# Recurrence of a hybrid encoder: loads of head 1 spread over four units, clamps one level later, the last gathering between the two running sums

### What does this kernel compute?

```python
def forget_gates(z, lb):
    f = lb + (1.0 - lb) * jax.nn.sigmoid(z)
    log_f = jnp.log(jnp.maximum(f, F_MIN))          # the clamp
    k = (1.0 - lb) * jax.nn.sigmoid(-z)
    return k, log_f

def step(S, inp):                                   # one chunk of one head
    qc, kc, vc, gc = inp
    b = jnp.cumsum(gc, axis=2)                      # the running sum
    o_inter = jnp.einsum('bhtk,bhkv->bhtv', qc * jnp.exp(b), S)
    diff = jnp.where(tri[:, :, None], b[:, :, :, None, :] - b[:, :, None, :, :], NEG_BIG)
    a = jnp.einsum('bhtk,bhsk,bhtsk->bhts', qc, kc, jnp.exp(diff))
    o = o_inter + jnp.einsum('bhts,bhsv->bhtv', a, vc)
    b_last = b[:, :, -1]
    S = jnp.exp(b_last)[..., None] * S + jnp.einsum('bhsk,bhsv->bhkv', kc * jnp.exp(b_last[:, :, None] - b), vc)
    return S, o

o = scan_forward(q, k_f, v, g_f) + flip(scan_forward(flip(q), flip(k_b), flip(v), flip(g_b)))
```

### Which lines change?

Three things in the recurrence. The four transfers that load head 1 (two of keys, queries, values) are no longer issued together behind the store of unit 2, but one each behind the stores of units 1 to 4. The clamps of the next head follow the gatherings of levels r = 4 and 5 instead of r = 3 and 4, and its logarithms the exponential of r = 6 instead of r = 5. VectorE's order at the end of a head is running sum of direction 0, last gathering, running sum of direction 1, instead of both sums and then the gathering.

```diff
--- before.py
+++ after.py
@@ -949,18 +949,20 @@
         with nc.Block() as block:
             @block.sync
             def _(sp):
-                def load_head(p):
+                def load_head(p, parts=range(4)):
                     w = p % 2
                     if p >= 2:
                         sp.wait_ge(w_ready, (p - 1) * R)
                         sp.wait_ge(o_mm, (p - 1) * NG)
                     rows = slice(p * P, (p + 1) * P)
-                    for d in range(2):
+                    for d in sorted({0, 1} & set(parts)):
                         sp.dma_start(k[w][:, d], hT[(d + 1) * HGW + p * P:(d + 1) * HGW + (p + 1) * P, :])\
                           .then_inc(k_in[w], 16)
-                    sp.dma_start(qT[w], hT[rows, :]).then_inc(q_in[w], 16)
-                    sp.dma_start(v[w], h[:, COL_I + p * P:COL_I + (p + 1) * P].rearrange("(t p) c -> p t c", p=P))\
-                      .then_inc(v_in[w], 16)
+                    if 2 in parts:
+                        sp.dma_start(qT[w], hT[rows, :]).then_inc(q_in[w], 16)
+                    if 3 in parts:
+                        sp.dma_start(v[w], h[:, COL_I + p * P:COL_I + (p + 1) * P].rearrange("(t p) c -> p t c", p=P))\
+                          .then_inc(v_in[w], 16)
 
                 def load_block(n):
 
@@ -1011,8 +1013,8 @@
                         for n in blocks[5:]:
                             load_block(n)
                     store_unit(i)
-                    if i == 2:
-                        load_head(1)
+                    if 1 <= i <= 4:
+                        load_head(1, (i - 1,))
                 store_head(HG_HEADS - 1)
                 for u in range(2):
                     sp.wait_ge(f_stored[u], 16 * (U // 2))
@@ -1211,7 +1213,7 @@
                         exp(hd, r)
                         if r == 3 and hd + 1 < HG_HEADS:
                             gates(hd + 1, 1 - w)
-                        if r == 5 and hd + 1 < HG_HEADS:
+                        if r == 6 and hd + 1 < HG_HEADS:
                             logarithms(hd + 1)
                         if r == 2:
                             copy_keys(hd, 1)
@@ -1297,13 +1299,12 @@
                     dve.wait_ge(z_done, p * 2 + d + 1)
                     clamp(d, SETUP + PER + (p - 1) * 2 + d + 1)
 
-                def run_sums(p):
-                    for d in range(2):
-                        dve.wait_ge(ln_done, p * 2 + d + 1)
-                        for c in range(NT):
-                            last = nc.vector.tensor_tensor_scan(E[:, d, c, 1:P + 1], lf[:, d, c * P:(c + 1) * P],
-                                                                f[:, d, c * P:(c + 1) * P], 0.0, ALU.add, ALU.add)
-                        last.then_inc(scanned, 1)
+                def run_sums(p, d):
+                    dve.wait_ge(ln_done, p * 2 + d + 1)
+                    for c in range(NT):
+                        last = nc.vector.tensor_tensor_scan(E[:, d, c, 1:P + 1], lf[:, d, c * P:(c + 1) * P],
+                                                            f[:, d, c * P:(c + 1) * P], 0.0, ALU.add, ALU.add)
+                    last.then_inc(scanned, 1)
 
                 def head(hd, w):
                     def differences(r):
@@ -1380,16 +1381,19 @@
                             states()
                         if r >= 3:
                             gather(r - 2)
-                        if r in (3, 4) and hd + 1 < HG_HEADS:
-                            prepare(hd + 1, r - 3)
+                        if r in (4, 5) and hd + 1 < HG_HEADS:
+                            prepare(hd + 1, r - 4)
                     if hd + 1 < HG_HEADS:
                         dve.wait_ge(pool_d, (hd + 1) * R)
-                        run_sums(hd + 1)
+                        run_sums(hd + 1, 0)
                     gather(R - 2)
+                    if hd + 1 < HG_HEADS:
+                        run_sums(hd + 1, 1)
 
                 prepare_first()
                 masks()
-                run_sums(0)
+                for d in range(2):
+                    run_sums(0, d)
                 for hd in range(HG_HEADS):
                     head(hd, hd % 2)
```

### What did one profiled run look like?

How to read it: one execution, slowest core, us unless ns; L and a number is a source line. 1 busy time by engine, 2 the same in 40 slices (tenths; PEclk the granted TensorE clock), 3 DMA queues, 4 the chain that set the end, 5 groups by cost and what they waited for, 6 DMA issues and landing times.

```text
span 2806.5 us, 44574 instructions
## 1 busy us (share of the span) xinstructions
PE 2675.0 (95%) x18224; PEld 2143.6 (76%) x18224; DVE 1828.3 (65%) x2297; ACT 1411.5 (50%) x1781; POOL 561.3 (20%) x492
## 2 busy tenths in 40 slices
PE   7999999989999979993999999999999999999998
PEld 5788888877888858882777777777777777777776
DVE  6212231768999766656776776677677677677788
ACT  2211221866556243331565566566566566556665
POOL 2001030004454334321001010110011001111334
PEclk9999999999999989995999999999999999999999
DMA  6478875666665464326688788778788788878984
GB/s 232 159 198 236 256 261 137 166 225 217 215 238 195 167 220 132 119 103 229 241 304 294 273 296 316 270 288 305 276 303 292 291 292 305 305 276 315 371 309 153
DMA packets 237452, 686.26 MB, mean 245 GB/s; under 512 B 18729, under 2 KB 65208, under 8 KB 232128
## 3 DMA queue, kind: packets, MB, share of 16 engines
q1 hardware_dynamic: 219904, 627.96, 63.3%
q0 software_dynamic: 17344, 55.44, 7.3%
HBM read 577.46 MB, written 105.88 MB: 243 GB/s over the span
## 4 chain that ended last, share of the span: by engine, by line
PE 49%; DMA 1%; POOL 1%; DVE 1%; issue 1%; ACT 0%; POOLq 0%; DVEq 0%; ACTq 0%
PE moe_strip L2465 11%; PE moe_down L2480 4%; PE moe_down L2481 4%; PE moe_down L2482 4%; PE moe_up L2480 4%; PE moe_gate L2480 4%; PE moe_gate L2482 4%; PE moe_gate L2481 4%; PE moe_up L2481 4%; PE moe_up L2482 4%; PE moe_up L2406 1%; PE moe_turn L2440 0%; POOL moe_minus_mean L2292 0%; DMA out<-moe_norm_x 0%; DMA y<-moe_out_p,moe_at_out 0%
## 5 line engine op out<-in xcount | busy, mean ns | idle before, releaser
L2673 DVE TENSOR_TENSOR pieces_low<-pieces_raw,moe_high 128x1024 fp32r<-128x1024 f32 x768 | 893.5, 1219 | 354.7 <-PE moe_strip L2465 344.3
L2565 ACT ACTIVATE moe_high<-pieces_raw 128x1024 fp32r<-128x1024 f32 x768 | 769.3, 1052 | 362.0 <-PE moe_up L2482 197.2
L2465 PE MATMUL moe_strip<-pieces_raw,moe_xT_p 128*32 128x256 f32 x4096 | 230.2, 383 | 1.0 <-ACT moe_xT_p L2577 1.0
L2465 PEld LDWEIGHTS moe_strip<-pieces_raw,moe_xT_p 128*32 128x32 f32 x4096 | 130.4, 111 | 96.6 <-issue 13.7
L2480 PE MATMUL moe_gate<-moe_high,moe_xT 128*128 128x512 f32 x512 | 202.3, 395 | 1.9 <-DVE pieces_low L2673 1.9
L2480 PE MATMUL moe_up<-moe_high,moe_xT 128*128 128x512 f32 x512 | 203.0, 396 | 1.2 <-DVE pieces_low L2673 1.2
L2480 PE MATMUL moe_down<-moe_high,moe_hdn 128*128 128x512 f32 x512 | 202.5, 395 | 0.0
L1030 POOL TENSOR_TENSOR hg_W<-hg_E 128x640 f32<-128x640 f32 (+1 forms) x92 | 165.8, 1829 | 179.2 <-DVE hg_E L1304 83.7
L2482 PE MATMUL moe_gate<-pieces_low,moe_xT 128*128 128x512 f32 x512 | 199.7, 390 | 0.0
L2481 PE MATMUL moe_up<-moe_high,moe_xT 128*128 128x512 f32 x512 | 199.6, 390 | 0.0
L2481 PE MATMUL moe_down<-moe_high,moe_hdn 128*128 128x512 f32 x512 | 199.5, 390 | 0.0
(11 more groups left out here) (365 smaller groups left out, 5747.4 us busy)
## 6 DMA issues: line engine op xcount, KB each, us to landing
pieces_raw<-in_w_gate_e SPq DMA_DIRECT2D x128, 1024.0 KB, 5.3
pieces_raw<-in_w_up_e SPq DMA_DIRECT2D x128, 1024.0 KB, 7.3
pieces_raw<-in_w_down_e SPq DMA_DIRECT2D x128, 1024.0 KB, 5.0
bias_fx<-xs SPq DMA_DIRECT2D x40, 1024.0 KB, 5.3
fr_raw<-in_w_in SPq DMA_DIRECT2D x16, 1024.0 KB, 9.2
ws<-fr_late_split SPq DMA_DIRECT2D x32, 512.0 KB, 4.8
bias_fw<-ws SPq DMA_DIRECT2D x32, 512.0 KB, 8.2
mo_gates<-h SPq DMA_DIRECT2D x20, 512.0 KB, 4.5
```

The lines of the kernel that those rows point to most:

```text
L2465: last = nc.tensor.matmul(strip_ps[j * CP:(j + 1) * CP, kind, :], x, raw[g % RAW][:, k * D + j * STRIP:k * D + (j + 1) * STRIP], start=sta ...
L2565: nc.scalar.activation(high[:, g % HI, cols], raw[g % RAW][:, cols], ACT.Copy).then_inc(hi_done, 1)
L2673: nc.vector.tensor_tensor(low[g % RAW][:, cols], raw[g % RAW][:, cols], high[:, g % HI, cols].bitcast(F32), ALU.subtract).then_inc(lo_done, 1)
```

### What were the times without the change?

| | |
|---|---|
| median of 3 runs | 2809.39 us (2809.33 to 2813.06) |
| profiled execution | 2808.32 us, span 2806.5 us |
| PE busy in the span | 2675.0 us (95%) |
| DVE / ACT / POOL busy | 65% / 50% / 20% |
| scans L1304 | first at 640.0 us, last at 898.4 us |
| background product L1061 to L1063 | 614.8 to 981.1 us |

### Did it help?

The edit hardly moved the run time (+0.17%).

| | before | changed |
|---|---|---|
| median of 20 runs each | 2810.16 us (2804.12 to 2814.31) | 2814.53 us (2810.30 to 2821.05) |
| ratio, 95% interval | | 1.0017 (1.0010 to 1.0024) |
| profiled execution | 2808.32 us, span 2806.5 us | 2818.72 us, span 2816.9 us |
| first to last matmul of the background product (first of its three lines) | 614.8 to 980.7: 365.9 us | 615.6 to 990.5: 374.9 us |

The changed kernel is slower by 0.17%, about 5 us. The recurrence carries the difference: in the two profiled executions the background product takes 9.0 us more, of 10.4 us in the span. The profiled execution of the changed kernel lies 4 us above its median, so the times of many runs say how much was lost, and the trace where it was lost.

What follows compares the result with a forecast made beforehand. In the recurrence TensorE was taken to have work ready nearly everywhere, so only its waits count. The terms -4 - 2 + 5.7 us sum to about nothing: 2809.0 us predicted, range 2803.0 to 2815.0.

Steps and rivals of the forecast that it cites:

- the spread loads: Head 0, tile 5 wait: about 6 us removed, less later waits for VectorE's first weights and states, counted as minus 4 us.
- the later clamps: Levels of the recurrence: clamps moved behind the gathering that TensorE waited 2.0 us for, counted as minus 2 us.
- the gathering between the sums: Ends of heads: VectorE waits for last pair products, next head starts later; plus 2.5, 0.5 and 2.7 us, saved waits included.

### Why was the prediction wrong, and where it was right?

The forecast was no change, as a sum of three terms for the parts of the change: minus 4 us for the spread loads, minus 2 us for the later clamps, plus 5.7 us for the gathering between the sums. Measured was 1.0017 (1.0010 to 1.0024), 2814.53 us against 2810.16 us: within the stated range of times, but slower by more than the measurement is uncertain. The loss comes from the third part. The gathering alone, put into the kernel before, took 2814.58 us, 1.0024 (1.0013 to 1.0035); the changed kernel with the gathering put back took 2809.08 us, 0.9999 (0.9990 to 1.0009). What failed are the two gains that were to pay for it: this last kernel has the loads and the clamps changed, and the minus 6 us forecast for the two would be a ratio of 0.9979.

In what follows the background product is the work that TensorE does between its own products; its time, from first to last matmul, was 365.9 us before and 374.9 us in the changed kernel. The states are the sums that VectorE carries from chunk to chunk, and TensorE waits for VectorE to take its products into them.

**The gathering: right in kind, and in size partly by luck.** The prediction said that VectorE would wait for the last pair products ahead of the second sum, and that the next head would start later. The trace has a wait of 2.61 us there, and from the first sum to the first weights of the next head 13.6, 11.8 and 13.9 us at the three changes of head, where it was 11.1, 11.2 and 11.1 us. That is 2.5, 0.6 and 2.7 us later, where up to 3.4 us were forecast. The prediction split the 8.49 us of the two sums into halves; in fact each takes 3.25 us by itself, and the second was longer before because a subtraction on GpSimd ran beside it, which now falls into VectorE's wait. With the gathering alone the background product took 371.2 us instead of 365.9 us, plus 5.3 us, against the 5.7 us of the sum. But the sum charged all of this to the three changes of head, and TensorE's waits there grew by 2.4 us only: 2.3 us more to turn the next head's keys and 2.3 to 2.4 us more for the states, less the 2.3 us that it waited ahead of the output products, which are saved, as foreseen. The rest came as other waits and, in one of two executions, as a stretch at half clock of 1.8 us, for which the sum had no term. How the loss divides between later work and half clock is not settled: with work for TensorE put ahead of the states, so that it waited at most 0.85 us there, the gathering still cost 4.6 us in the medians of two kernels, 2808.93 and 2804.37 us.

**The loads: a step that failed.** In the kernel before TensorE waited 4.27 us for a tile of the background product, issued behind four loads of head 1, and ran at half clock behind the wait. The prediction put the end of both at 6 us and took 2 us off for waits for VectorE's first weights and states. The wait did end, and the granted clock there rose from 0.84 to 1.00, but with this part alone the background product took 366.1 us instead of 365.9 us, and the time did not change, 0.9995 (0.9985 to 1.0004). TensorE comes 6 us earlier to the first head's keys, yet VectorE comes no earlier to the states: its running sums end 33.7 us behind the first matmul in both kernels. TensorE now waits 0.22 us for the weights and 2.68 us for the states, and the half clock behind that wait costs 1.8 us. So 4.7 us of the 6 us went, where the prediction had priced this at 2 us. What is left, 1.4 us in head 0, is less than two executions of one kernel differed by elsewhere (364.8 and 367.5 us), and head 1 lost 1.6 us in this one behind a wait of 2.02 us for VectorE, where the pair products ran at half clock, 4.10 us instead of 2.47 us. The interval of this run alone just reaches the forecast of minus 4 us (0.9986); the waits in its trace, and the 0.9999 with loads and clamps together, speak against it. Here the end of a wait of the fullest engine was worth only as much as the engine next behind it was ahead.

**The clamps: the other step that failed.** TensorE waited 2.0 us for VectorE in a level of head 1, and the prediction let that wait vanish because the clamps would stand behind, not ahead of, the gathering that ended it. But the clamps of the two directions stand in two successive levels. When both move one level on, those of the first direction come to stand where those of the second stood, and the next level gets clamps as well. These are VectorE's lines ahead of the gathering (L1343) that ended TensorE's wait, in the kernel before and then, with the level behind it, with the clamps alone changed:

```profile
779.37 0.82 DVE L1278 TENSOR_SCALAR hg_lf<-hg_f 128x1280 f32<-128x1280 f32 x1
780.23 0.83 DVE L1280 TENSOR_SCALAR hg_f<-hg_f 128x1280 f32<-128x1280 f32 x1
...
787.78 1.65 DVE L1343 COPY_PREDICATED bias_table<-hg_mask,hg_l 128x512 f32<-128x512 uint8 x3
```

```profile
777.15 0.81 DVE L1278 TENSOR_SCALAR hg_lf<-hg_f 128x1280 f32<-128x1280 f32 x1
778.00 0.83 DVE L1280 TENSOR_SCALAR hg_f<-hg_f 128x1280 f32<-128x1280 f32 x1
...
785.54 1.65 DVE L1343 COPY_PREDICATED bias_table<-hg_mask,hg_l 128x512 f32<-128x512 uint8 x3
...
787.09 0.82 DVE L1278 TENSOR_SCALAR hg_lf<-hg_f 128x1280 f32<-128x1280 f32 x1
787.94 0.83 DVE L1280 TENSOR_SCALAR hg_f<-hg_f 128x1280 f32<-128x1280 f32 x1
```

With this part alone the wait measured 2.02 us, and the time was 1.0006 (0.9997 to 1.0016), which leaves no room for the gain of 2 us (0.9993). The place that the first direction's clamps left had cost nothing: there they had filled time in which VectorE had to wait for ScalarE's exponential anyway. These are VectorE's lines around it in the kernel before and in the changed kernel:

```profile
767.30 1.77 DVE L1278 TENSOR_SCALAR hg_lf<-hg_f 128x1280 f32<-128x1280 f32 x1
769.11 1.87 DVE L1280 TENSOR_SCALAR hg_f<-hg_f 128x1280 f32<-128x1280 f32 x1
...
772.71 1.49 DVE L1319 TENSOR_TENSOR hg_W<-hg_W,hg_qT 128x1280 f32<-128x1280 f32 x1 [0.99 <-ACT hg_W L1200]
```

```profile
776.23 1.49 DVE L1320 TENSOR_TENSOR hg_W<-hg_W,hg_qT 128x1280 f32<-128x1280 f32 x1 [3.64 <-ACT hg_W L1202]
```

The two clamp instructions stood in a gap that is now 3.64 us of idling instead of 0.99 us. In all seven executions with the later clamps TensorE paid 1.6 to 2 us more in head 1: three have a second wait of 1.97 to 1.99 us in the next level, the other four ran at half clock behind the first wait and had no second one. Without the later clamps there is one wait of 2.0 us and no second (four executions, one of them with half clock behind it).

**The clock.** In the changed kernel a granted clock of 0.91 to 0.94 was read around each of the four waits for the states (2.15 to 2.69 us), which is full speed with a part at half, 1.2 GHz; around the waits of 1.0 to 1.5 us at the same places in the kernel before it was 1.00. With the gathering alone the same waits of 2.1 us left it at 1.00 five times of six, in two executions. The prediction had no term for half clock behind new waits: about 7 us in this execution, against 3.4 us before. The Trainium skill's page "TensorE: Matmul & The Clock Gate", section "What's actually happening", says that the gate sets the clock by how busy the engine has been lately and runs free of the kernel's start, so that the point of change varies between runs; the two executions of one kernel, one with half clock behind a wait of 2.13 us and one without it behind 2.14 us, agree.

### What carries over to other kernels?

Price the end of a wait by the engine that comes next: when a wait of the fullest engine is taken away, follow it to the next thing that it needs, and count only what that comes earlier. An instruction that depends on another engine's last work should not be put ahead of work on which the next stage starts; here 1.7 us of gathering drew 2.6 us of waiting in front of a running sum. Work that sits in a gap can cost nothing, so look at what ended the idle time around it in every repetition of the loop before moving it; and when several instructions move by one place, look at what moves into the place that each of them leaves.

### What did the runs show of the hardware that was not expected?

The granted clock fell to half behind waits as short as 2.0 to 2.7 us, but not behind all of them: 2.02 us was followed by 0.79 of the clock over 8 us where clamps alone or loads alone were changed, and 2.04 us by 1.00 in the kernel before. In the pair products of head 1 the eleven profiled executions have 14 waits of 1.97 to 2.02 us for VectorE, and half clock followed five of them. One kernel profiled twice showed both, and the price of such a stretch was 1.6 to 1.8 us. So a trace of a single execution can show or hide a few us that another does not.

A scan of 128 x 128 on VectorE has a median of 0.397 us and a longest of 2.479 us among the 80 of the kernel before; the long ones stand where GpSimd's subtraction of 128 x 1280 (2.35 us) runs beside them. The Trainium skill's page "GPSIMD Engine Reference", section "1. Specifications", says that GpSimd shares its interfaces to SBUF with VectorE, with contention for instructions of VectorE that read two inputs from it. A scan here reads two, and the trace agrees: ten scans without the subtraction beside them took 3.25 us, twenty with it 8.49 us.
